# In the first layer's last expert tile, VectorE sums all 128 rows of the second table

**Profiler page.** One profiled execution on the slowest core, in us unless ns is written; L12 is line 12 of the kernel. 1 busy time (PEld: TensorE's weight loads), 2 busy tenths in 40 slices (PEclk: granted clock), 3 DMA queues, 4 the chain that ended last, 5 costly groups with the idle time before them and its releaser, 6 DMA issues. The chain is left out here.

```text
span 5335.6 us, 39436 instructions
## 1 busy us (share of the span) xinstructions
PE 3269.5 (61%) x12134; PEld 1736.9 (33%) x12134; DVE 3771.8 (71%) x7372; ACT 676.1 (13%) x1632; POOL 2757.0 (52%) x2849
## 2 busy tenths in 40 slices
PE   7988878994705417046976886789360632606326
PEld 1457734561202102012423774555120211202112
DVE  1036664379799797997853666627979979799784
ACT  0012122110101001012010222311010100101001
POOL 0012231146777776777671223115777777777775
PEclk9989988997958759578998997799795876958769
DMA  7100042179999999999994000018999999999999
GB/s 270 48 9 2 1 130 93 70 283 399 409 409 404 409 396 408 409 400 387 411 417 189 3 1 18 17 71 332 397 409 409 403 409 397 410 409 398 409 402 365
DMA packets 444560, 1495.90 MB, mean 280 GB/s; under 512 B 47624, under 2 KB 55936, under 8 KB 442560
## 3 DMA queue, kind: packets, MB, share of 16 engines
q0 software_dynamic: 368640, 1342.34, 63.5%
q1 hardware_dynamic: 75712, 151.05, 8.0%
HBM read 1478.87 MB, written 11.73 MB: 279 GB/s over the span
## 5 line engine op out<-in xcount | busy, mean ns | idle before, releaser
L1837 PE MATMUL ps<-z,o 128*128 128x512 f32 x2356 | 1163.0, 622 | 520.3 <-DMA z<-in_peer_v,experts 337.7
L1869 DVE CUSTOM_DVE_ANT_0 z<-z,ps 128x1024 f32<-128x1024 f32 x1176 | 1406.4, 1217 | 62.2 <-DMA z<-in_peer_u,experts 28.6
L1636 POOL DMA_INDIRECT z<-in_peer_u,experts x1176 | 1112.7, 946 | 541.9 <-DVE state L1869 243.6
L1636 POOL DMA_INDIRECT z<-in_peer_v,experts x1178 | 1114.6, 946 | 441.1 <-issue 262.5
L1894 DVE SCALAR_TENSOR_TENSOR ps<-z,state,ps 128x1024 f32<-128x1024 f32 x579 | 743.0, 1283 | 340.0 <-DMA z<-in_peer_v,experts 339.6
L1837 PEld LDWEIGHTS ps<-z,o 128*128 128x128 f32 x2356 | 415.6, 194 | 1261.7 <-ACT o L1729 705.1
L1744 PE MATMUL ps<-const,hT 128*128 128x128 f32 x80 | 17.8, 396 | 1163.6 <-ACT o L1729 1163.6
L1744 PEld LDWEIGHTS ps<-const,hT 128*128 128x128 f32 x80 | 14.4, 207 | 1168.8 <-ACT o L1729 1015.2
L1729 ACT ACTIVATE o<-const,state 128x128 f32<-128x128 f32 x640 | 244.4, 399 | 1070.9 <-PE ps L1837 1066.3
L438 PE MATMUL ps<-w,hT 128*128 128x512 f32 (+1 forms) x576 | 223.9, 551 | 7.4 <-DMA w<-in_w_in 6.5
L1752 PE MATMUL ps<-hT,w 128*128 128x512 f32 x512 | 223.9, 593 | 1.7 <-ACT hT L1651 1.7
(11 more groups left out here) (392 smaller groups left out, 5351.3 us busy)
## 6 DMA issues: line engine op xcount, KB each, us to landing
w<-in_w_in SPq DMA_DIRECT2D x15, 2048.0 KB, 8.5
w<-in_w_mod SPq DMA_DIRECT2D x12, 2048.0 KB, 7.9
gate<-in_w_mod SPq DMA_DIRECT2D x96, 256.0 KB, 3.0
z<-in_peer_v,experts POOLq DMA_INDIRECT x1178, 11.9
z<-in_peer_u,experts POOLq DMA_INDIRECT x1176, 13.3
w<-in_peer_wq SPq DMA_DIRECT2D x8, 2048.0 KB, 13.3
w<-in_w_out SPq DMA_DIRECT2D x4, 2048.0 KB, 11.8
scores<-rows SPq DMA_DIRECT2D x8, 1024.0 KB, 9.5
```

Of the source, the lines that this page charges most:

```text
L1636: eng.indirect_dma_start(slot, None, at_layer_rows(table), bass.IndirectOffsetOnAxis(ap=m.experts[:, t % 2, k:k + 1], axis=0)).then_inc(lo ...
L1837: mm = eng.matmul(m.ps[:, 4 + n, :], m.diag[:, (done + q) % DIAGS, :], row_j[:, n * 512:(n + 1) * 512], start=(q == 0), stop=(q == SLOTS / ...
L1869: eng.tensor_tensor_reduce(row_j, row_j, h_rows, 1.0, 0.0, ALU.mult, ALU.add, m.acts[:, k:k + 1]).then_inc(used_v, 1)
```

**Timings so far.**

| | us |
|---|---|
| Median of three runs (lowest, highest) | 5339.98 (5332.41, 5342.02) |
| The profiled execution, its own time | 5337.39 |
| Span of its profile | 5335.6 |
| VectorE busy | 3771.8 (71%) |
| TensorE busy, matmul | 3269.5 (61%) |
| GpSimd busy | 2757.0 (52%) |
| Packets of the gathers' DMA queue | 63.5% of 16 engines' span |

**Computes.**

```python
def block(x):                                   # 128 tokens
    ...                                         # idx, g: 8 heads x 16 experts of each token
    act = jax.nn.gelu(jnp.einsum('nhkd,nd->nhk', U[idx], x))
    return jnp.einsum('nhk,nhkd->nd', g * act, V[idx])
...
x = x + gate2 * peer_ffn(h2, p)
...
h = rms_norm(x, p['norm1_g']) * (1 + scale1) + shift1      # the next layer
... = split_cols(h @ p['w_in'], IN_SPLITS)
```

**Patch.** In the first layer's last tile, VectorE's loop takes the even rows too, the first by `tensor_scalar` and all others in one chain through `acc`. TensorE's and ScalarE's loops over the rows end after the projection, so no diagonals and no sum of TensorE's are made. The closing operations are two where there were three. `rows_used` counts those rows as VectorE's, and GpSimd waits for VectorE's count before it loads one of these buffers again. All other tiles, and the second layer, are as before.

```diff
--- before.py
+++ after.py
@@ -1515,10 +1515,13 @@
     return k % 2 == 0
 
 
-def rows_used(j):
+def rows_used(j, last_by_vector=False):
+
 
     t, rest = j // (2 * SLOTS), j % (2 * SLOTS)
-    by_t = t * SLOTS // 2 + sum(by_tensor(k) for k in range(max(rest - SLOTS + 1, 0)))
+    by_t = t * SLOTS // 2
+    if not (last_by_vector and t == TILES - 1):
+        by_t += sum(by_tensor(k) for k in range(max(rest - SLOTS + 1, 0)))
     return j + 1 - by_t, by_t
 
 
@@ -1626,9 +1629,9 @@
                                 eng.wait_ge(used_v, by_v)
                                 eng.wait_ge(used_t, by_t)
                             if old is not None:
-                                by_v, by_t = rows_used(old)
+                                by_v, by_t = rows_used(old, ahead)
                                 last = old % (2 * SLOTS) - SLOTS
-                                if last >= 0 and by_tensor(last):
+                                if last >= 0 and by_tensor(last) and not (ahead and old >= IN_RING):
                                     eng.wait_ge(used_t, by_t)
                                 else:
                                     eng.wait_ge(used_v, by_v)
@@ -1721,6 +1724,8 @@
                         project_ahead()
                     eng.wait_ge(cube_ready, t + 1)
                     eng.activation(m.cube, m.cube, ACT.Tanh, scale=0.7978845608028654).then_inc(tanh_ready, 1)
+                    if ahead and t == LAST:
+                        break
                     eng.wait_ge(weights_ready, t + 1)
                     done = t * SLOTS // 2
                     for q in range(SLOTS // 2):
@@ -1869,7 +1875,7 @@
                     eng.tensor_tensor_reduce(row_j, row_j, h_rows, 1.0, 0.0, ALU.mult, ALU.add, m.acts[:, k:k + 1]).then_inc(used_v, 1)
 
                 def weigh(t):
-                    eng.wait_ge(used_v, rows_used((2 * t + 1) * SLOTS - 1)[0])
+                    eng.wait_ge(used_v, rows_used((2 * t + 1) * SLOTS - 1, ahead)[0])
                     gelu(eng.tensor_tensor(m.cube, m.acts, m.acts, ALU.mult))
                     gelu(eng.tensor_scalar(m.cube, m.cube, 0.044715, 1.0, ALU.mult, ALU.add))
                     eng.tensor_tensor(m.cube, m.cube, m.acts, ALU.mult).then_inc(cube_ready, 1)
@@ -1885,17 +1891,22 @@
                 def add_row(t, k):
                     j = (2 * t + 1) * SLOTS + k
                     row_j = row_here(eng, j)
-                    if k == 1:
+                    if k == (0 if ahead and t == LAST else 1):
                         if t == 0:
                             eng.wait_ge(*rest_q_kept("list", PER * NB - 1))
                         ins = eng.tensor_scalar(acc, row_j, m.weight[:, k:k + 1], None, ALU.mult)
                     else:
-                        eng.wait_ge(used_v, rows_used(j)[0] - 1)
+                        eng.wait_ge(used_v, rows_used(j, ahead)[0] - 1)
                         ins = eng.scalar_tensor_tensor(acc, row_j, m.weight[:, k:k + 1], acc, ALU.mult, ALU.add)
                     ins.then_inc(used_v, 1)
 
                 def residual(t):
-                    eng.wait_ge(used_v, rows_used((2 * t + 2) * SLOTS - 1)[0])
+                    eng.wait_ge(used_v, rows_used((2 * t + 2) * SLOTS - 1, ahead)[0])
+                    if ahead and t == LAST:
+                        eng.tensor_tensor(m.sum, acc, m.gate[:, 1, 1, :], ALU.mult).then_inc(sums, 1)
+                        eng.wait_ge(sums, 3 * t + 1)
+                        eng.tensor_tensor(m.x[:, t, :], m.x[:, t, :], m.sum, ALU.add).then_inc(sums, 1)
+                        return
                     eng.wait_ge(sum_kept, t + 1)
                     eng.tensor_tensor(m.sum, m.sum, acc, ALU.add).then_inc(sums, 1)
                     eng.wait_ge(sums, 3 * t + 1)
@@ -1921,7 +1932,7 @@
                                                   ALU.add).then_inc(in_mean, 1)
                     weigh(t)
                     for k in range(SLOTS):
-                        if not by_tensor(k):
+                        if not by_tensor(k) or (ahead and t == LAST):
                             add_row(t, k)
                         if t + 1 < TILES and k < RANK_STEPS:
                             rank_step(eng, m, o, sems, t + 1, k)
```

**Predicted.** VectorE's chain was to replace the gathers as the phase's bound: 11.1 us lost less 1.9 given back, net 9.2, plus 0.8 for a colder start. 5340.0 + 9.2 + 0.8 = 5350.0 us, range 5344 to 5356.

**After the run.** About level: a run takes 0.29% more time than it did.

| | before | after |
|---|---|---|
| Median of 13 runs each (lowest, highest), us | 5336.78 (5332.05, 5342.02) | 5352.43 (5344.84, 5355.91) |
| Ratio after to before, 95% interval | | 1.0029 (1.0020 to 1.0037) |
| Profiled execution, its own time, us | 5337.39 | 5353.41 |
| Its span, us | 5335.6 | 5351.6 |
| TensorE busy, matmul, us | 3269.5 | 3143.6 |

The kernel became slower by 15.6 us, the difference of the medians. The interval of the ratio makes that 11 to 20 us.

The account below looks back on a forecast made before the run.

Parts of the forecast that it names:

- the gathers bound the phase before, with VectorE half idle: First layer's last expert tile, second table's rows: VectorE works 1.29 us in each pair of 2.484 us, then waits for the transfer.
- the gathers' pace is GpSimd's issue pace, 1.24 us a row: Second table's rows, last tile: an issue takes 0.94 us and follows the last by 0.30, so a row every 1.24 us.
- a chained addition takes 1.29 + 0.04 = 1.33 us: VectorE's chain in the last tile: 1.29 us plus a 0.04 us semaphore wait a row, above the gathers' 1.24.
- a longer handover through two semaphores: Between chained additions, strongest way to a clearly slower time: 0.07 us for 0.04, adding 3.8 us, to 5354 us.
- row 1 starts when it did before: Start of the second table's rows: row 1 still starts at 2670.44 us, since its transfer lands then.
- ScalarE's copy and one closing operation give back 1.9 us: Closing of the last tile: 4.4 us from row end to residual end becomes two operations of 2.5 us, 1.9 back.
- more time for the projection gains nothing: Projection before the second table's rows: its last products end at 2665.8 us, before those rows are first used; no gain.
- TensorE's rest makes the next stage's start colder: After the phase: TensorE rests throughout, so the next stage may cost up to one more microsecond; 0.8 us in the sum.
- 11.1: Loss forecast for the 128 rows, in us: row 127 ends at 2839.3, where it ended at 2828.24 before.
- no difference over 0.2%: Whole kernel's time within 0.2%: chance 0.53, against 0.43 for slower and 0.04 for faster by over 0.2%.

**Why the prediction was right in its mechanism and too small in one term.**

The main cause of the slower time is that VectorE, doing all 128 rows in one dependent chain, needs 1.39 us a row where the gathers deliver one each 1.26 us. The phase of the second table's 128 rows in that tile grew from 159.8 to 178.1 us. With the rows added into two accumulators in turn, so that no addition waits for the one just before it, the phase was 160.1 us and the kernel's time that of the kernel before (ratio 0.9999, 0.9989 to 1.0008), although VectorE still did every row and TensorE none.

- That the gathers bound the phase before, with VectorE half idle: confirmed. VectorE waited 77.3 us for transfers in 63 additions before and not once after. GpSimd then waited for VectorE's buffers instead. With TensorE left a quarter of the rows, three chained additions fitted into four gathers and nothing was lost (ratio 0.9990, 0.9980 to 0.9999).
- That the gathers' pace is GpSimd's issue pace, 1.24 us a row: a misreading. The prediction divided VectorE's 63 additions of odd rows into 63 intervals, but there are 62, of 2.524 us: the rows landed 1.26 us apart while the issues came each 1.24. The DMA engines were full, at 417 GB/s, and the time from issue to landing grew from 6.5 to 8.8 us over the phase. So the transfers were the limit, and not the instruction that starts them. The forecast doesn't change by it, as it uses only that VectorE's pace lies above the gathers'.
- That a chained addition takes 1.29 + 0.04 = 1.33 us: this is the step that failed. It was 1.39. The 0.04 was read from closing operations with one wait ahead of them; an addition here has two, the row's transfer first and the addition before second, and that costs 0.10. With the two waits in the other order the pace was 1.325 us, what was forecast, and the phase 169.6 us. With a third wait, already met, it was 1.42. Each of these two was measured in one run, over 128 rows. The missing 0.062 us makes 126 x 0.062 = 7.8 us. The prediction named a longer handover through two semaphores as its strongest way to a slower time, but at 0.07 us, 5354 us.
- That row 1 starts when it did before, 2.03 us after the first multiplication, held back by its transfer: a misreading. The addition that started then was that of row 3, as VectorE had only the odd rows; row 1 was the first multiplication itself. In the changed kernel row 0 comes first and row 1 follows 1.40 us later, at the pace of the chain. The sum is 0.6 us too high by it.
- That ScalarE's copy and one closing operation give back 1.9 us: confirmed, 4.4 us became 2.5.
- That more time for the projection gains nothing: confirmed. Its last products ended 2.6 us before the first row of the second table was used before, and 2.5 after.
- That TensorE's rest makes the next stage's start colder, for up to 1 us: not shown. From the end of the closing to the first product of the scan stage it took 59.9 us before and 61.6 after. But it took 62.1 us with TensorE at work on a quarter of the rows, and 60.7 with three waits ahead of each addition, 61.7 with two accumulators and 61.7 with the two waits in the other order, in all of which it rested throughout. The granted clock was 0.50 of full speed, the 1.2 GHz level, while TensorE rested. No runs tell these 2 us from spread, and none shows the 0.8 us that the forecast has for it.

The sum by measured sizes: 11.1 + 7.8 - 0.6 - 1.9 = 16.4 us, as between the two traces in this phase and closing; between the medians it is 15.6. Forecast were 10.0, 0.19%, just inside the band of 0.2%, and 0.29% was measured, outside it: the outcome that the prediction held the likelier, no difference over 0.2%, did not come. The absolute 5352.4 us lies within the range of 5344 to 5356, 2.4 from the forecast 5350.0. That it is so close is in part luck: the forecast started from 5340.0, the median of three runs, and the thirteen runs before have 5336.8, so a base that was 3.2 us high made up for more than half of what the change was put too low.

On the price of a semaphore the Trainium skill, "VectorE: DVE Perf Modes", section "The DRAIN you can't avoid", says that eight copies take as long with a semaphore after each as with one after the last, so that the semaphore costs nothing extra there. Here every addition signals a semaphore in all runs, and what differs is whether it waits for the one just before: 1.19 us from start to start without that wait, 1.325 to 1.42 with it. So "costs nothing extra" does not carry over to such a chain; the measurement decides.

**What to carry to other kernels.**

Before work is moved onto an idle engine, compare the pace of the whole chain there, start to start and with its waits, with the pace of what feeds it: under the feed's pace the move is free, over it every item pays the difference. Take the feed's pace from where its data arrives and not from where it is issued, and count the intervals, one fewer than the items. Read the handover from an instruction with the same number and order of waits, not from the nearest one that is chained. A second accumulator takes a chain apart; where it doesn't fit, try the wait that is met last ahead of the one that is met early.

**What the runs showed of the hardware.**

The order of two waits ahead of a chained VectorE instruction changed the gap: 0.10 us with the long-met wait first, 0.04 us with it second, and 0.13 us with two long-met waits first. Additions of 128 x 1024 numbers that took a row and a sum in PSUM and wrote the sum back, and waited only for the one before the last, overlapped: 1.19 us from start to start at 1.29 us each. Gathers of 128 rows of 4 KB could be issued each 1.24 us and landed each 1.26, at 417 GB/s with the DMA engines full. "Perfetto Trace Analysis" of the Trainium skill, section "Identifying Dependency Chains", notes that an instruction which waits for several engines may get instructions of its own for the further waits put ahead of it. The 0.03 us for one more wait would agree with that, but no view shown here has such instructions. Why the order counts as well no run here shows.
